# Residual norms of a three-layer block: seven tiles' sums moved in front of the last six products, the first root moved ahead of a scaled copy, four small steps for five

**Profiler page.** One profiled execution on the slowest core, in us unless ns is written; L12 is line 12 of the kernel. 1 busy time (PEld: TensorE's weight loads), 2 busy tenths in 40 slices (PEclk: granted clock), 3 DMA queues, 4 the chain that ended last, 5 costly groups with the idle time before them and its releaser, 6 DMA issues.

```text
span 2141.7 us, 28433 instructions
## 1 busy us (share of the span) xinstructions
PE 2112.3 (99%) x10254; PEld 1719.6 (80%) x10254; DVE 1154.8 (54%) x1755; ACT 1002.6 (47%) x1431; POOL 973.9 (45%) x421
## 2 busy tenths in 40 slices
PE   8999999999999999999999999999999999999998
PEld 6788888888887777777888888888777788888886
DVE  6876666422477788877422212330677655666422
ACT  6325544343455556554634334453566553444432
POOL 4444544456543333325544456566211243444563
PEclk9999999999999999999999999999999999999999
DMA  8764566823344343423233323354321132333232
GB/s 349 263 217 128 207 228 249 221 89 95 98 141 144 137 143 118 169 68 118 82 96 97 92 81 94 106 139 152 104 63 41 50 108 83 96 101 94 81 101 72
DMA packets 74480, 273.82 MB, mean 128 GB/s; under 512 B 8648, under 2 KB 11592, under 8 KB 67994
## 3 DMA queue, kind: packets, MB, share of 16 engines
q1 hardware_dynamic: 71018, 266.77, 38.2%
q10 hardware_dynamic: 3376, 5.90, 0.9%
HBM read 269.24 MB, written 8.12 MB: 130 GB/s over the span
## 4 chain that ended last, share of the span: by engine, by line
PE 77%; issue 14%; POOL 5%; DVE 3%; DMA 1%; ACT 0%; SPq 0%; POOLq 0%; DVEq 0%; ACTq 0%
PE bank L586 64%; POOL wlo L535 5%; PE bank L1035 3%; PE bank L1107 2%; PE bank L609 1%; PE bank L1092 1%; PE bank L1056 1%; PE bank L1075 1%; DMA ada_first<-ada_d 1%; PE bank L613 1%; DVE x L1736 1%; PE bank L976 1%; PE bank L730 1%; DVE sq L1732 0%; DVE ada_first L1763 0%
## 5 line engine op out<-in xcount | busy, mean ns | idle before, releaser
L535 POOL TENSOR_TENSOR wlo<-raw,whi 128x1024 fp32r<-128x1024 f32 x382 | 928.6, 2438 | 1098.7 <-ACT whi L1177 1098.4
L1177 ACT ACTIVATE whi<-raw 128x1024 fp32r<-128x1024 f32 x382 | 400.7, 1055 | 555.2 <-PE bank L586 545.6
L586 PE MATMUL bank<-h_hi,whi 128*128 128x512 f32 x1632 | 640.3, 392 | 0.1
L586 PE MATMUL bank<-h_hi,wlo 128*128 128x512 f32 x1632 | 635.5, 389 | 0.0
L586 PE MATMUL bank<-h_lo,whi 128*128 128x512 f32 x1632 | 635.1, 389 | 0.0
L586 PEld LDWEIGHTS bank<-h_hi,whi 128*128 128x128 f32 x1632 | 306.3, 188 | 67.9 <-issue 4.6
L586 PEld LDWEIGHTS bank<-h_hi,wlo 128*128 128x128 f32 x1632 | 306.3, 188 | 64.3
L586 PEld LDWEIGHTS bank<-h_lo,whi 128*128 128x128 f32 x1632 | 306.4, 188 | 62.7
L586 PE MATMUL bank<-g_hi,whi 128*128 128x512 f32 x592 | 230.3, 389 | 0.0
L586 PE MATMUL bank<-g_lo,whi 128*128 128x512 f32 x592 | 230.3, 389 | 0.0
L586 PE MATMUL bank<-g_hi,wlo 128*128 128x512 f32 x592 | 230.3, 389 | 0.0
(11 more groups left out here) (354 smaller groups left out, 2833.6 us busy)
## 6 DMA issues: line engine op xcount, KB each, us to landing
raw<-f_in_d SPq DMA_DIRECT2D x88, 512.0 KB, 3.6
raw<-m_d SPq DMA_DIRECT2D x65, 512.0 KB, 3.7
ada_f<-ada_d SPq DMA_DIRECT2D x24, 1024.0 KB, 6.5
raw<-g_in_d SPq DMA_DIRECT2D x44, 512.0 KB, 3.6
raw<-w_in_d SPq DMA_DIRECT2D x41, 512.0 KB, 3.6
csb<-cs_d SPq DMA_DIRECT2D x32, 640.0 KB, 6.2
ada_a<-ada_d SPq DMA_DIRECT2D x16, 1024.0 KB, 5.1
raw<-a_in_d SPq DMA_DIRECT2D x24, 512.0 KB, 6.0
```

The costliest lines, as they stand in the source:

```text
L535: nc.gpsimd.tensor_tensor(wlo[:, s], raw[:, s], whi[:, s].bitcast(F32), ALU.subtract).then_inc(lo_ready, 1)
L586: mm = nc.tensor.matmul(psum[bank][:], w[:, s, kk, :], xs[part == "lo"][:, k, :], start=first and kk == 0 and i == 0, stop=last and kk == ...
L1177: nc.scalar.activation(whi[:, s], raw[:, s], ACT.Copy).then_inc(hi_ready, 1)
```

**Starting point.**

- time, median of 3 (us): 2143.68 (2143.41 to 2144.44)
- time of the profiled execution (us): 2143.56
- span of the profile (us): 2141.7
- TensorE matmul busy: 2112.3 us, 99%
- TensorE weight load busy: 1719.6 us, 80%
- VectorE busy: 1154.8 us, 54%
- ScalarE busy: 1002.6 us, 47%
- GpSimd busy: 973.9 us, 45%
- mean granted TensorE clock: 0.997

**Reference program.**

```python
def rms_normalize(x):
    xf = x.astype(jnp.float32)
    xf = xf * lax.rsqrt(jnp.mean(xf * xf, axis=-1, keepdims=True) + EPS)
    return xf.astype(x.dtype)
...
    y = short_conv_mixer(h, ...)          # or ssd_mixer, or swiglu_ffn
    x = x + gate * rmsnorm(y, norm_g[i, 1])
    ...
    h = rmsnorm(x, norm_g[i, 2]) * (1.0 + scale) + shift
    y = swiglu_ffn(h, f_w_in[i], f_w_out[i])
    x = x + gate * rmsnorm(y, norm_g[i, 3])
```

**Patch.** Three things at each of the four residuals. First, `residual_roots` is cut in two: the sums of the first seven tiles (`seven_sums`, 16 small matmuls) are now issued inside the last chunk of the eighth tile, before its last two k-tiles, that is before its last six products. For this the loop of two passes over `down` is written out on TensorE. Second, on ScalarE the first root is taken before the scaled copy of the eighth tile, not after it; VectorE's wait for that copy moves to the step that uses it. Third, the new sum of squares is (own·R1 + 2·cross)·R1 + s in four steps, of which one lies before the wait for the cross sums and three behind it; before, it was own·R1·R1 + s in three steps ahead of that wait, and two behind it.

```diff
-            def chunk(c, it, n, bank, ktiles, k0, xs, first, last, wait_in=None):
+            def chunk(c, it, n, bank, ktiles, k0, xs, first, last, wait_in=None, late=None):
...
                     k = k0 + kk
+                    if late is not None and kk == ktiles - 2:
+                        late()
...
-            def residual_roots(r, sums):
+            def seven_sums(r, sums):
 
                 pe.wait_ge(acc_a, 6 * (r + 1))
                 pair_sums(sums[:, 0, :], unit[:, 0:2], True)
                 pe.wait_ge(acc_c, 6 * (r + 1))
                 pair_sums(sums[:, 2, :], unit[:, 1:3], False)
+
+            def residual_roots(r, sums):
+
                 pe.wait_ge(weighted, r + 1)
                 pe.wait_ge(ya_out, KD * (r + 1))
                 pair_sums(sq[:, 1, :], last_w[:, r, :], False).then_inc(s_done, 1)
...
-                single("a_out", u, xs=(g_hi, g_lo))
+                single("a_out", u, xs=(g_hi, g_lo), late=(lambda: seven_sums(0, sums)) if u == KD - 1 else None)
...
-                with pe.Fori(0, 2) as it:
-                    down(f"f_out{n}", it, (g_hi, g_lo))
+                down(f"f_out{n}", 0, (g_hi, g_lo))
+                down(f"f_out{n}", 1, (g_hi, g_lo), lambda: seven_sums(1 + 2 * n, sums))
                 residual_roots(1 + 2 * n, sums)
...
-                    chunk(C0["m_out"] + 2 * m + u, 0, 0, b, CH, CH * u, (m_hi, m_lo), u == 0, u == 1)
+                    chunk(C0["m_out"] + 2 * m + u, 0, 0, b, CH, CH * u, (m_hi, m_lo), u == 0, u == 1,
+                          late=(lambda: seven_sums(2, sums_m)) if m == KD - 1 and u == 1 else None)
...
                 if m == KD - 1:
                     split_hi(last)
+                    first_of_roots(r)
                     act.wait_ge(xy_out, r + 1)
...
-                if m == KD - 1:
-                    first_of_roots(r)
-                else:
+                if m < KD - 1:
                     split_hi(c + RING + chunks - 1)
...
                         TT(sums[:, 1, :], sums[:, 1, :], ta[:, 1, :], ALU.add).then_inc(cross_out, 1)
-                        read_out(t)
                         return
...
-                step(TT(once, own_sum(), root[:, R1, :], ALU.mult))
-                step(TT(last, once, root[:, R1, :], ALU.mult))
-                step(TT(base, last, ssum[:], ALU.add))
+                own = root[:, LAST, :]
+                step(TT(own, own_sum(), root[:, R1, :], ALU.mult))
                 dve.wait_ge(s_done, sums_done(r, 1))
-                step(STT(out=grown_sum, in0=cross, scalar=2.0, in1=root[:, R1, :], op0=ALU.mult, op1=ALU.mult))
-                TT(ssum[:], grown_sum, base, ALU.add).then_inc(s_ready, 1)
+                step(STT(out=doubled, in0=cross, scalar=2.0, in1=own, op0=ALU.mult, op1=ALU.add))
+                step(TT(grown_sum, doubled, root[:, R1, :], ALU.mult))
+                TT(ssum[:], grown_sum, ssum[:], ALU.add).then_inc(s_ready, 1)
 
                 def grown(k):
+                    if k == KD - 1:
+                        read_out(T0[name] + k)
                     return step.note(TT(sq[:, k % 2, :], y[:, k, :], psum[7][:], ALU.mult))
```

More of the change, by code:

```diff
@@ L596, in bank_of, with single @@
                 return b
-            def single(name, u, it=0, n=0, xs=(h_hi, h_lo), wait=True, c=None):
+            def single(name, u, it=0, n=0, xs=(h_hi, h_lo), wait=True, c=None, late=None):
                 b = bank_of(T0[name] + u, it, n)
-                chunk(C0[name] + (u if c is None else c), it, n, b, CH, 0, xs, True, True, I0[name] if wait else None)
+                chunk(C0[name] + (u if c is None else c), it, n, b, CH, 0, xs, True, True, I0[name] if wait else None, late)
             def four(name, n):
@@ L696, in first_four, with down @@
                             hi_lo(i, k)
-            def down(name, it, xs):
+            def down(name, it, xs, late=None):
                 for m in range(4):
@@ L703, in down @@
                     for u, n in enumerate((6, 5, 6, 5)):
-                        chunk(C0[name] + 4 * m + u, it, 16, b, n, k, xs, u == 0, u == 3, I0[name] if m == 0 else None)
+                        chunk(C0[name] + 4 * m + u, it, 16, b, n, k, xs, u == 0, u == 3, I0[name] if m == 0 else None,
+                              late if m == u == 3 else None)
                         k += n
@@ L1716, in low, with residual @@
                 lo_part(h_lo[:, k, :], tb[:, k % 2, :], h_hi[:, k, :], I0[phase] + k)
-            def residual(r, i, phase, y):
+            def residual(name, r, i, phase, y):
                 inverse(roots(r, 0), R1)
-                cross, grown_sum = (psum[5][:, i:S:P] for i in (0, SUMW))
-                once, last = (psum[4][:, i * NT:(i + 1) * NT] for i in range(2))
-                base = root[:, LAST, :]
-                step(TT(once, own_sum(), root[:, R1, :], ALU.mult))
-                step(TT(last, once, root[:, R1, :], ALU.mult))
-                step(TT(base, last, ssum[:], ALU.add))
+                cross, grown_sum, doubled = (psum[5][:, i:S:P] for i in (0, SUMW, SUMW + 1))
+                own = root[:, LAST, :]
+                step(TT(own, own_sum(), root[:, R1, :], ALU.mult))
                 dve.wait_ge(s_done, sums_done(r, 1))
-                step(STT(out=grown_sum, in0=cross, scalar=2.0, in1=root[:, R1, :], op0=ALU.mult, op1=ALU.mult))
-                TT(ssum[:], grown_sum, base, ALU.add).then_inc(s_ready, 1)
+                step(STT(out=doubled, in0=cross, scalar=2.0, in1=own, op0=ALU.mult, op1=ALU.add))
+                step(TT(grown_sum, doubled, root[:, R1, :], ALU.mult))
+                TT(ssum[:], grown_sum, ssum[:], ALU.add).then_inc(s_ready, 1)
                 def grown(k):
+                    if k == KD - 1:
+                        read_out(T0[name] + k)
                     return step.note(TT(sq[:, k % 2, :], y[:, k, :], psum[7][:], ALU.mult))
@@ L1858, in _ @@
             residual_sums("a_out", 0, y, sums)
-            residual(0, 1, "f_in0", y)
+            residual("a_out", 0, 1, "f_in0", y)
             def ffn(n):
@@ L1889, in ffn @@
                 residual_sums(f_out, 1 + 2 * n, y, sums)
-                residual(1 + 2 * n, 2 + 2 * n, ("m_in", "w_in")[n], y)
+                residual(f_out, 1 + 2 * n, 2 + 2 * n, ("m_in", "w_in")[n], y)
             dve.wait_ge(brow_wr, 16)
@@ L2074, in _ @@
             residual_sums("m_out", 2, y_m, sums_m)
-            residual(2, 3, "f_in1", y_m)
+            residual("m_out", 2, 3, "f_in1", y_m)
             ffn(1)
```

**Effect.** The kernel needs nearly the same time, 0.33% more.

The changed kernel takes 2150.27 us (median of 8 runs, 2149.61 to 2151.45) against 2143.41 us of the kernel before (8 runs, 2142.61 to 2144.44): a ratio of 1.0033, 95% interval 1.0024 to 1.0042, 6.9 us slower. The profiled execution took 2151.08 us.

What follows compares the result with a forecast made beforehand. TensorE was taken to bound the kernel at the residuals: sums push the finished tile back 1.77 us, only 0.9 us of queueing disappears, the second root moves from 4.45 to 5.8 us; four losses of about 1.4 us give 2149.2 us (2146.0 to 2151.5).

Steps and rivals of the forecast that it cites:

- TensorE is full where the sums were put: End of a residual's last tile: 16 sums stay on full TensorE, so last product and finished tile move back 1.77 us.
- The move wins back only the queueing: Last square of a residual: it lay finished about 0.9 us before its sums began; only that queueing disappears.
- The cross sums, not the own sum, set the second root: Residual's end: cross add ends at 4.08 us, token sums take 1.06, three 0.20 us steps follow; root at 5.8, before 4.45.
- The first root ahead of the scaled copy gains nothing: ScalarE at each residual: the reordering gains nothing, as ScalarE is free at that time in either order.
- The written-out loop is neutral: TensorE's loop of two passes: unrolling it was taken as neutral.
- The sum: 1.4 us a residual, 5.6 us in all: All four residuals: each loses about 1.4 us, together 5.6 us, +0.26%.
- The way to the other side: Sums between long products cost 0.3 us, not 1.77, weight loads hidden; kernel near 2143.3 us; chances: faster 0.04, within 0.2% 0.26.

**Why the prediction was right.**

The change made the kernel slower, 2150.27 us against 2143.41 us, and the cause is the place of the 16 sums of the first seven tiles: from behind the last product they went in front of the last six products, where TensorE had no idle time to take them in. With them put back behind the last product, and everything else of the change kept, the kernel took 2143.42 us beside 2143.55 us of the kernel before; with the sums in front, but ScalarE's old order and the old five steps, it took 2149.41 us; with eight of the 16 sums in front, 2146.21 us. Times inside a residual are counted from one mark in every kernel: the start of the last six products or, where sums stand in front of them, of those sums.

*TensorE is full where the sums were put, so the finished tile moves back by their whole time.* Right. The prediction put this push at 1.77 us; the last product starts 1.81 us later from the mark (2.94 us against 1.13), and ScalarE's square of the last tile 1.82 us later (3.38 us against 1.56). The sums themselves take 1.70 us there, and the first product behind them takes 0.32 us to the next in place of 0.23.

*The move wins back only the queueing before the sums of the last square, about 0.9 us.* Right for these eight sums: they began 3.13 us from the mark before the change and 4.12 us after it, so 0.83 us of the push came back, and the first root (the one that gives the norm of `y`) is 1.05 us later (5.27 us against 4.22). But this is not what the residual loses. The second root (of the new sum of x²), which sets the next phase, loses 1.60 us (7.41 us against 5.81), because after the change it hangs on the cross sums (those of x·gy, the residual stream times the gated branch, over all channels). VectorE's add of the last tile's cross product is pushed by 1.81 us. Its token sums on TensorE had begun 0.35 us behind the end of that add and now begin 0.06 us behind it, so only 0.29 us comes back there. VectorE takes up their result 1.26 us after they begin, in place of 1.39 us, when its three earlier steps still held it up: 0.13 us more. The added step costs 0.21 us: 1.81 - 0.29 - 0.13 + 0.21 = 1.60 us. The prediction's forecast of 1.4 us a residual was added up along this second path, and not from the 0.9 us.

*The cross sums, not the own sum, set the second root after the change, so one step moved behind them costs.* Right. In the changed kernel VectorE waits 0.86 us for them after its first step, and still 0.24 us with the three early steps of before. By the traces the step is worth 0.21 us a residual at the second root and 0.12 us at the next product (10.67 us from the mark against 10.55 us with the old order and steps); the times are too close to show it. With the sums behind the last product it costs nothing that can be seen (9.07 us against 9.08 us of the kernel before), since the two early steps saved there win as much.

*The first root ahead of the scaled copy gains nothing, since ScalarE is free at that time in either order.* The outcome is right, the reason is not. With the sums in front and the copy first, the copy (0.77 us) stands in the way: the first root comes 1.36 us after the start of the last square's sums, and 1.15 us with the root first. These 0.21 us are won at the first root and lost again, because VectorE then waits for the cross sums anyway.

*The written-out loop is neutral.* Right as far as it was tried: it is there in the kernel with the sums put back, which is level with the kernel before.

*The sum: 1.4 us a residual, 5.6 us in all.* Somewhat small: 1.6 us and 6.4 us by the traces, 6.9 us by the medians. The terms mis-sized lie from the cross add on. Counted from the end of the product stream, as the prediction did (the mark above plus 1.36 us), that add ended at 4.12 us where 4.08 was forecast; its token sums start 0.06 us later still, where nothing was forecast, and take 1.15 us instead of 1.06; and 0.11 us pass until VectorE starts, where 0.06 was put without a row. The second root came at 6.05 us where 5.8 was forecast.

*The way to the other side: sums that nearly vanish between long products.* It did not happen: the sums took 1.70 us between the products, where this rival gave them 0.3 us. The weight loads of the kernel after (PEld, TensorE's loads of the operand that stays in the array; start us, us, engine, line, operation, out<-in, count) don't hide there either:

```profile
1378.13 1.98 PEld L733 LDWEIGHTS bank<-unit,sums 128*128 128x128 f32 x16
1380.03 0.19 PEld L588 LDWEIGHTS bank<-g_hi,whi 128*128 128x128 f32 x1
```

Each sum loads a 128 x 128 block of its own and streams only 112 columns; the 16 loads stand one behind the other from 1378.13 us, and the next product's load comes 1.90 us after the first of them, 0.119 us for each. That the loads set this pace was not tried. The Trainium skill's page "TensorE: Matmul & The Clock Gate", section "LDWEIGHTS (loading the stationary operand)", gives columns / 1.2 ns for a load, which makes an estimate of 107 ns for 128 columns. The pace of the sums in the trace is near that estimate, with starts of the eight sums of the last square 0.89 us / 8 = 0.111 us apart before the change; the record of a single load is longer, 0.19 us.

**What to carry to other kernels.**

Moving work "in front" on an engine that is full moves everything behind it back by about the same amount, here 1.81 us for sums that take 1.70 us; it pays only where the engine would otherwise idle. Work that runs while other engines finish the last tile fills a wait. Weigh a move by the push that it causes against the queueing that it removes, and do so on the path that sets the next phase: the sums of the last square won back 0.83 us, but the cross sums, which set the second root, only 0.29 us. Steps saved ahead of a wait are worth only the time until the awaited result is there: the two saved here (about 0.4 us) won 0.21 us with the sums behind the last product, and nothing with the sums in front, where VectorE waited 0.24 us with all three. Count the steps behind the operand that arrives last, and look again which one that is once something has moved.

**What was not expected of the hardware.**

The profiled spans differ by 7.5 us, more than the medians, and 1.1 us of that lies where nothing was changed. Near the end of the attention TensorE waits 2.93 us for VectorE in both kernels, and behind that wait its granted clock is lower. Two stretches around this place in the kernel before (stretch in us; its length; busy us and count of TensorE's matmuls, its weight loads, VectorE, ScalarE and GpSimd; granted clock; share of the DMA engines; GB/s):

```profile
1675.80:1679.80 4.00, 4.00 (x28) 3.26 (x29) 3.93 (x14) 2.47 (x8) 0.00 (x0) 0.57 0.40 135
1679.80:1682.10 2.30, 2.30 (x12) 1.90 (x11) 1.45 (x3) 0.76 (x2) 0.00 (x0) 1.00 0.00 0
```

The same stretches of the kernel after:

```profile
1682.00:1686.00 4.00, 4.00 (x27) 3.30 (x28) 3.93 (x14) 2.35 (x7) 0.00 (x0) 0.50 0.45 135
1686.00:1688.30 2.30, 2.30 (x7) 1.82 (x7) 1.48 (x3) 0.90 (x2) 0.00 (x0) 0.52 0.00 0
```

and of the kernel with the sums put back:

```profile
1675.50:1679.50 4.00, 4.00 (x27) 3.30 (x28) 3.93 (x14) 2.33 (x7) 0.00 (x0) 0.50 0.40 131
1679.50:1681.80 2.30, 2.30 (x8) 1.83 (x7) 1.46 (x3) 0.90 (x2) 0.00 (x0) 0.62 0.00 0
```

In the first stretch the clock stands at its lower level (0.50 is 1.2 of 2.4 GHz). In the kernel before it is back at the end of that stretch (0.57), in the two others only within the second: 12 matmuls run in those 2.30 us in one case, 7 or 8 in the others. A product of attention probabilities and values was 6.43 us later in the kernel after than in the kernel before just ahead of the slow products (1683.03 against 1676.60) and 7.51 us just behind them (products at 1691.59 against 1684.08). The kernel with the sums put back has the same low stretch and a span 0.8 us above that of the kernel before, though its residuals are level and its median is too. So about a microsecond of a single profiled span seems to belong to the execution here and not to the kernel. No pair of profiles of one kernel shows it; the eight runs of the kernel before alone spread over 1.8 us (2142.61 to 2144.44 us). For this reason the residuals are compared from their own mark.
